# Another placing and another order for the first output tiles of a recurrent mixer: buffers, the engine that splits the output weights, and a third tile in the first group

## What was changed

1. **Buffers.** `yt_first_h/l` hold 8 blocks instead of 10 and lie elsewhere; the rows of tile 0 (126 and 130 KB) lie on space that is free when block 7's `y` is stored. Block 8's rows get `yt_ninth_h/l` of their own. `wo_raw[2]`, `[3]`, `[4]` lie on other space, so that piece 2 waits for `u_done`, piece 3 for `g_done` and piece 4 for `v_done` of the last block.
2. **POOL** makes all five high pieces (`wo_high`), 0 to 2 from `g_done` on, without the wait for block 8's scans, 3 and 4 around `store_y(8)`, and then the low pieces 2 and 3. ScalarE makes none, and VectorE makes the low pieces 0, 1 and 4.
3. **TensorE.** `project_first` takes in tile 2 (its output in banks 3 and 4, its rows of 9 blocks loaded from `b_done` of the last block on). Tile 0 and tile 1 begin one after the other with blocks 0 to 5. The order of `turn_half`, `project_half` and `route` behind it is moved by one tile, and tiles 0 and 1 are turned into banks 0 and 1.
4. **VectorE and ScalarE** follow in new orders for tiles 0 to 3.

The diff, cut; from `low_ready` on only added and kept lines are shown.

```diff
-    wo_raw = [place(f"wo_raw{s}", [P, 2 * D], F32, kb) for s, kb in enumerate((110, 118, 126, 88, 96))]
+    wo_raw = [place(f"wo_raw{s}", [P, 2 * D], F32, kb) for s, kb in enumerate((110, 118, 88, 96, 134))]
...
-    yt_first_h = [place(f"yt_first_h{s}", [P, NB, P], F32R, kb) for s, kb in enumerate((139, 104))]
-    yt_first_l = [place(f"yt_first_l{s}", [P, NB, P], F32R, kb) for s, kb in enumerate((144, 134))]
+    NF1 = NB - 2
+    yt_first_h = [place(f"yt_first_h{s}", [P, NF1, P], F32R, kb) for s, kb in enumerate((126, 142))]
+    yt_first_l = [place(f"yt_first_l{s}", [P, NF1, P], F32R, kb) for s, kb in enumerate((130, 104))]
+    yt_ninth_h = place("yt_ninth_h", [P, 2, P], F32R, 82)
+    yt_ninth_l = place("yt_ninth_l", [P, 2, P], F32R, 83)
...
+    out_banks = lambda t: (3, 4) if t == 2 else ((0, 1), (2, 7))[t % 2]
+    turn_bank = lambda t, half: half if t < 2 else 4 + half
...
+            sp.wait_ge(sem["ada_done"], N_ADA)
+            for i in range(2):
+                load_wo(i)
+            sp.wait_ge(sem["y_stored"], 32 * (NB - 2))
+            for part in range(2):
+                first_load(0, part)
+            sp.wait_ge(sem["u_done"], NB)
+            sp.wait_ge(sem["wg_l_ready"], NB)
+            load_wo(2)
             sp.wait_ge(sem["router_ready"], 1)
             sp.dma_start(router[:, :, 0:E], router_w[0].rearrange("(k p) e -> p k e", p=P)).then_inc(sem["late_loaded"], 16)
-
-            def first_load(t, part, lo, hi, loaded):
-                dst = (yt_first_h, yt_first_l)[part][t]
-                sp.dma_start(dst[:, lo:hi, :].bitcast(F32), y_scr[part, t, :, lo:hi, :]).then_inc(loaded, 16)
+            sp.wait_ge(sem["g_done"], NB)
+            load_wo(3)
...
-            sp.wait_ge(sem["y_stored"], 32 * (NB - 2))
             sp.wait_ge(sem["gate_done"], 12 * NB)
             for part in range(2):
-                first_load(0, part, 0, NB - 2, sem["yt_first_loaded"])
-            first_load(1, 0, 0, NB - 2, sem["yt_second_loaded"])
+                first_load(1, part)
             sp.wait_ge(sem["v_done"], 2 * NB)
-            first_load(1, 1, 0, NB - 2, sem["yt_second_loaded"])
+            load_wo(4)
             sp.wait_ge(sem["y_stored"], 32 * (NB - 1))
             for t in range(2):
                 for part in range(2):
-                    first_load(t, part, NB - 2, NB - 1, sem["yt_ninth_loaded"])
+                    ninth_load(t, part)
+            sp.wait_ge(sem["b_done"], 2 * NB)
+            for part, dst in enumerate((yt_h, yt_l)):
+                sp.dma_start(dst[0][:, 0:NB - 1, :].bitcast(F32), y_scr[part, 2, :, 0:NB - 1, :]).then_inc(sem["yt_loaded_a"], 16)
...
-            pool.wait_ge(sem["g_done"], NB)
-            pool.wait_ge(sem["scan_done"], 2 * (NB - 1))
-            for i in range(2):
-                if i == 1:
-                    pool.wait_ge(sem["y_done"], NB - 1)
-                    pool.wait_ge(sem["y_stored"], 32 * (NB - 2))
-                    pool.wait_ge(sem["y_h_ready"], NB - 2)
-                    nc.gpsimd.tensor_scalar(y_h[:], y[:], 1.0, 0.0, ALU.mult, ALU.add).then_inc(sem["y_h_ready"], 1)
+            def wo_high(i):
                 pool.wait_ge(wo_loaded[i], 16)
                 nc.gpsimd.tensor_scalar(act_h[:, 2 * i * D:(2 * i + 2) * D], wo_raw[i][:], 1.0, 0.0, ALU.mult, ALU.add
                                         ).then_inc(sem["wo_h_ready"], 1)
+
+            pool.wait_ge(sem["g_done"], NB)
+            for i in range(3):
+                wo_high(i)
+            pool.wait_ge(sem["y_done"], NB - 1)
+            pool.wait_ge(sem["y_stored"], 32 * (NB - 2))
+            pool.wait_ge(sem["y_h_ready"], NB - 2)
+            nc.gpsimd.tensor_scalar(y_h[:], y[:], 1.0, 0.0, ALU.mult, ALU.add).then_inc(sem["y_h_ready"], 1)
+            wo_high(3)
             store_y(NB - 2)
+            wo_high(4)
+            for i in range(2, 4):
+                cols = slice(2 * i * D, (2 * i + 2) * D)
+                pool.wait_ge(sem["wo_h_ready"], i + 1)
+                nc.gpsimd.tensor_tensor(act_l[:, cols], wo_raw[i][:], act_h[:, cols].bitcast(F32), ALU.subtract
+                                        ).then_inc(sem["wo_l_by_pool"], 1)
             store_y(NB - 1)
...
-                    for i in range(2, NB // 2):
-                        act.wait_ge(wo_loaded[i], 16)
-                        copy(act_h[:, 2 * i * D:(2 * i + 2) * D], wo_raw[i][:]).then_inc(sem["wo_h_last"], 1)
...
-            wo_low(2)
             low_y(NB - 1)
-            wo_low(3)
             wo_low(4)
...
+            residual(2, 0)
+            residual(2, 1)
             keep_turned(0)
-            residual(2, 0)
-            keep_part(0)
-            residual(2, 1)
-            keep_turned(1)
             find_rstd(2)
             scale_rows(2)
+            keep_part(0)
+            residual(3, 0)
+            keep_turned(1)
             keep_part(1)
-            residual(3, 0)
+            residual(3, 1)
             keep_turned(2)
-            keep_part(2)
-            residual(3, 1)
             find_rstd(3)
             scale_rows(3)
+            keep_part(2)
...
+            def low_ready(n):
+                if n // 2 in (2, 3):
+                    pe.wait_ge(sem["wo_l_by_pool"], n // 2 - 1)
+                else:
+                    pe.wait_ge(sem["wo_l_ready"], min(n // 2 + 1, 3))
+
             def project_first():
 
+                def parts(t, n):
+                    if n == NB - 1:
+                        return [yy[:, t * P:(t + 1) * P] for yy in (y_h, y_l)]
+                    if t == 2:
+                        return [yy[0][:, n, :] for yy in (yt_h, yt_l)]
+                    if n == NB - 2:
+                        return [yy[:, t, :] for yy in (yt_ninth_h, yt_ninth_l)]
+                    return [yy[t][:, n, :] for yy in (yt_first_h, yt_first_l)]
+
+                def high(t, n):
+                    pe.wait_ge(sem["wo_h_ready"], n // 2 + 1)
+                    yh, yl = parts(t, n)
                     for half in range(2):
+                        mm(out_bank(t, half), yh, wo_h[:, n, half_cols[half]], start=(n == 0), stop=False)
                     for half in range(2):
+                        mm(out_bank(t, half), yl, wo_h[:, n, half_cols[half]], start=False, stop=False)
+
+                def low(t, n, last=False):
+                    low_ready(n)
+                    yh, yl = parts(t, n)
+                    for half in range(2):
+                        ins = mm(out_bank(t, half), yh, wo_l[:, n, half_cols[half]], start=False, stop=last)
+                        if last:
+                            ins.then_inc(sem["proj_done"], 1)
+
+                pe.wait_ge(sem["yt_first_loaded"], 32)
+                pe.wait_ge(sem["conv_done"], 6 * NB)
+                for n in range(6):
+                    high(0, n)
+                pe.wait_ge(sem["yt_second_loaded"], 32)
+                pe.wait_ge(sem["sig_done"], 12 * NB)
+                for n in range(6):
+                    high(1, n)
+                for n in range(6, NB - 2):
                     for t in range(2):
+                        high(t, n)
+                for n in range(4):
+                    for t in range(2):
+                        low(t, n)
                 pe.wait_ge(sem["yt_ninth_loaded"], 64)
                 for t in range(2):
+                    high(t, NB - 2)
+                for n in range(4, NB - 2):
+                    for t in range(2):
+                        low(t, n)
+                pe.wait_ge(sem["yt_loaded_a"], 32)
+                pe.wait_ge(sem["gelu_done"], NB)
+                for n in range(NB - 1):
+                    high(2, n)
+                for n in range(NB - 2):
+                    low(2, n)
                 pe.wait_ge(sem["y_l_ready"], NB)
                 for t in range(2):
+                    high(t, NB - 1)
                 for t in range(2):
+                    low(t, NB - 2)
+                    low(t, NB - 1, last=True)
+                high(2, NB - 1)
+                low(2, NB - 2)
+                low(2, NB - 1, last=True)
...
+            def route_first():
+                pe.wait_ge(sem["gate5_ready"], 2)
+                pe.wait_ge(sem["router_ready"], 5)
+                mm(bank(6)[:, 2 * P:2 * P + E], ones_row[:], shift_sum[:], start=True, stop=True)
+                route(0)
+
             project_first()
             for j in range(2):
+                spread(2 + j, bank(5 + j))
             pe.wait_ge(sem["late_loaded"], 16)
+            for t in range(2):
+                turn_half(t, 0)
+                turn_half(t, 1)
+                project_half(3, t, {4: route_first, 8: lambda: add_parts(0)} if t == 0 else route_under(1))
+            for half in range(2):
+                turn_half(2 + half, 0)
+                turn_half(2 + half, 1)
+                project_half(4, half, route_under(2 + half))
+            turn_half(4, 0)
+            for t in range(5, NT):
```

(55 more changed lines are left out.)

64 lines of the change are left out of this document (13 added, 51 removed).

## The program it belongs to

```python
z_lat = h_lat @ w_in                                  # 1024 x 2560: g (1280) and u (1280)
u = centred_dwconv(u)                                 # 4 taps along a row of the grid
for d, reverse in enumerate((False, True)):
    r, i = sigmoid(u @ w_a[d] + b_a[d]), sigmoid(u @ w_x[d] + b_x[d])    # block diagonal, 10 blocks of 128
    log_a = -8 * r * softplus(-lam[d])
    y = y + diag_scan(exp(log_a), sqrt(-expm1(2 * log_a)) * (i * u), h_end, reverse)
x = x + gate2 * ((gelu(g) * y) @ w_out)               # 1024 x 1280 @ 1280 x 1024: the output projection
h = modulate(rms_norm(x), ...)                        # then router, top-k, experts, final norm
```

## The kernel as it stood

| | |
|---|---|
| runs shown | 3, median 1684.53 us (1684.43 to 1685.65) |
| profiled execution, first to last instruction | 1683.0 us |
| the median's distance from that span | 1.5 us, what lies around the instructions |
| TensorE busy in the span | 1623.3 us (96%) |
| VectorE, ScalarE, POOL busy | 1374.6, 1208.4, 219.0 us |

### Its profile

How to read it: one execution, slowest core, us unless ns; L and a number is a source line. 1 busy time by engine, 2 the same in 40 slices (tenths; PEclk the granted TensorE clock), 3 DMA queues, 4 the chain that set the end, 5 groups by cost and what they waited for, 6 DMA issues and landing times.

```text
span 1683.0 us, 21964 instructions
## 1 busy us (share of the span) xinstructions
PE 1623.3 (96%) x7933; PEld 1337.4 (79%) x7933; DVE 1374.6 (82%) x1091; ACT 1208.4 (72%) x1091; POOL 219.0 (13%) x154
## 2 busy tenths in 40 slices
PE   4999999998999899999999999999999999999995
PEld 2787888786788788888888888888888888888884
DVE  4587888789435699889899888898988988988896
ACT  4688888886113287877778778777787777877774
POOL 1300000002003111020210201202102021020010
PEclk8999999998999999999999999999999999999998
DMA  9233533434658399999999999999999999999995
GB/s 369 83 96 119 174 119 119 139 125 152 213 201 353 117 379 368 394 369 408 379 365 408 373 401 380 361 408 377 379 401 362 406 382 359 414 369 390 386 356 219
DMA packets 107655, 512.08 MB, mean 304 GB/s; under 512 B 11434, under 2 KB 37704, under 8 KB 56400
## 3 DMA queue, kind: packets, MB, share of 16 engines
q1 hardware_dynamic: 99712, 483.31, 73.7%
q0 software_dynamic: 7632, 27.92, 5.9%
q10 hardware_dynamic: 256, 0.08, 0.0%
HBM read 479.76 MB, written 31.52 MB: 304 GB/s over the span
## 4 chain that ended last, share of the span: by engine, by line
PE 89%; DVE 5%; DMA 2%; ACT 1%; issue 1%; SPq 0%; POOL 0%; ACTq 0%; DVEq 0%; POOLq 0%
PE psum L1668 14%; PE psum L1670 14%; PE psum L1676 14%; PE psum L1722 7%; PE psum L1729 7%; PE psum L1724 7%; PE psum L1371 6%; PE psum L1372 5%; PE psum L1373 5%; PE psum L1488 2%; PE psum L1709 2%; PE psum L1489 2%; PE psum L1490 2%; DMA xbuf<-in_x_dram 1%; PE psum L1384 1%
## 5 line engine op out<-in xcount | busy, mean ns | idle before, releaser
L1257 DVE TENSOR_TENSOR part_l<-raw,part_h 128x2048 fp32r<-128x2048 f32 x381 | 849.8, 2288 | 58.2 <-ACT part_h L606 57.3
L606 ACT ACTIVATE part_h<-raw 128x2048 fp32r<-128x2048 f32 x384 | 720.7, 1917 | 155.6 <-PE psum L1676 85.0
L1668 PE MATMUL psum<-part_h,xgT_h 128*128 128x512 f32 x1024 | 284.5, 395 | 1.2 <-DVE xgT_l L1320 1.2
L1670 PE MATMUL psum<-part_h,xgT_l 128*128 128x512 f32 x1024 | 280.1, 390 | 0.0
L1676 PE MATMUL psum<-part_l,xgT_h 128*128 128x512 f32 x1024 | 279.8, 390 | 0.0
L1670 PEld LDWEIGHTS psum<-part_h,xgT_l 128*128 128x128 f32 x1024 | 192.8, 188 | 40.8
L1676 PEld LDWEIGHTS psum<-part_l,xgT_h 128*128 128x128 f32 x1024 | 192.5, 188 | 40.8
L1668 PEld LDWEIGHTS psum<-part_h,xgT_h 128*128 128x128 f32 x1024 | 189.2, 189 | 38.1 <-DVE xgT_l L1320 1.4
L1722 PE MATMUL psum<-part_h,hidT_h 128*128 128x512 f32 x512 | 157.7, 389 | 1.7 <-DVE hidT_l L1269 1.7
L1724 PE MATMUL psum<-part_h,hidT_l 128*128 128x512 f32 x512 | 157.6, 389 | 0.0
L1729 PE MATMUL psum<-part_l,hidT_h 128*128 128x512 f32 x512 | 136.8, 389 | 0.0
(11 more groups left out here) (283 smaller groups left out, 2220.3 us busy)
## 6 DMA issues: line engine op xcount, KB each, us to landing
raw<-in_exp_w_gate_dram SPq DMA_DIRECT2D x128, 1024.0 KB, 6.7
raw<-in_exp_w_up_dram SPq DMA_DIRECT2D x128, 1024.0 KB, 6.0
raw<-in_exp_w_down_dram SPq DMA_DIRECT2D x128, 1024.0 KB, 8.8
ada_piece<-in_ada_w_dram SPq DMA_DIRECT2D x16, 1024.0 KB, 6.3
ada_buf<-in_ada_w_dram SPq DMA_DIRECT2D x8, 1024.0 KB, 12.3
u_raw<-in_a_w_in_dram SPq DMA_DIRECT2D x10, 512.0 KB, 3.7
g_raw<-in_a_w_in_dram SPq DMA_DIRECT2D x10, 512.0 KB, 8.5
y_scr<-y_h POOLq DMA_DIRECT2D x10, 512.0 KB, 3.8
```

The costliest lines, as they stand in the source:

```text
L606: return nc.scalar.activation(dst, src, ACT.Identity)
L1257: v.tensor_tensor(part_l[slot][:], raw[slot][:], part_h[high][:].bitcast(F32), ALU.subtract).then_inc(sem["part_l_ready"], 1)
L1668: mm(dst, xgT_h[slot][:, i, :], wh[:, f, :], start=(i == 0), stop=False)
L1670: mm(dst, xgT_l[slot][:, i, :], wh[:, f, :], start=False, stop=False)
```

## Timing with the edit

Slower: a run takes 0.7% more time than it did.

The changed kernel takes 1695.76 us (median of 4 runs, 1694.51 to 1696.79), the kernel before 1684.48 beside it (4 runs, 1684.05 to 1685.65). The ratio is 1.007, 95% interval 1.0058 to 1.0082: **11.3 us slower**, inside the forecast's range. The profiled execution took 1696.70 us.

What follows compares the result with a forecast made beforehand. TensorE was taken to bound the kernel, waiting on VectorE's chain of blocks 8 and 9. Losses of 28.3 us after against 13 before gave +15 us on 1684.5, so 1699.5 us; range 1688 to 1703.

Steps and rivals of the forecast that it cites:

- POOL and VectorE take turns: Blocks 8 and 9: each engine waits for the other's instruction to end; VectorE's chain grows by 14.3 us.
- Scans are held: VectorE's block 8 scans: no row showed it; assumed 1.7 us for each POOL copy, 5.1 us for three.
- the case: The main forecast for the whole kernel: 1699.5 us, by itself 1696 to 1703, chance 0.63.
- scans are not held: Rival, block 8: y(8) ends 5.1 us earlier, low 1's wait shrinks as much; 1694.5 us, chance 0.13.
- the subtractions hold little: Rival, VectorE's chain: 9.1 us shorter, one slow stretch goes, about 11 us less; 1688.5 us, chance 0.07.
- low 1: TensorE in project_first waits 8.0 us for low piece 1, to 413.5, with a slow stretch behind it.
- tile 2's rows: TensorE in project_first waits 4.1 us for these rows, asked for at b(9), plus 2.2 for the clock.
- scaling of `x`: Behind project_first, TensorE waits 2.4 us for residual(1,0)'s scaling, needed by tile 3's first half.
- the wait for h2T: TensorE at route(0) waits 5.8 us, less 0.5 of router work, for VectorE's later copy; 2.2 for the clock.
- three slow-clock stretches: TensorE loses 2.2 us each behind the waits for low 1, tile 2's rows and h2T: 6.6 us.
- a fourth stretch: TensorE's clock: within the case's two to four stretches, yet also named under the worse outcome above 1703, chance 0.05.
- the 13 of before: TensorE around the last mixer block before the change: 9.0 us of waits plus 2.2 and 1.8 of slow clock.

Runs made afterwards that it cites:

- kernel 1: The changed kernel with POOL's two subtractions cut to 8 of 2048 columns; 1685.84 us, 9.9 under the changed kernel.
- Kernel 2: The changed kernel with POOL's first three high copies cut to 8 of 2048 columns; 1690.13 us, 5.6 under the changed kernel.
- 6: Kernel 5 with high pieces 3 and 4 on ScalarE and low products of blocks 0 to 3 ahead of high ones of 6 and 7; 1676.55 us.
- 7: Kernel 6 with high piece 2 on ScalarE too, and TensorE's order moved with it; 1679.25 us.
- 5: Kernel 4 with low pieces 2 and 3 on VectorE behind y_l(9), their products later, and keep_part(0) ahead of tile 2's second half; 1680.54 us.
- 3: The changed kernel with VectorE's keep_turned(0) ahead of tile 2's residual; 1693.06 us, 2.7 under the changed kernel.
- 4: Kernel 3 with tile 1's residual also ahead of tile 0's norm on VectorE; 1689.10 us, 6.7 under the changed kernel.

## Afterwards

### Why the prediction was right, and where its sizes were off

**POOL and VectorE take turns: right, and shown.** The chain was to grow by 14.3 us. The end of b(9) against the end of the last gate product is 406.59 - 387.25 = 19.3 us before and 419.53 - 386.33 = 33.2 after: 13.9. The end of y(8) came 2.86 us behind that point before and 392.63 - 386.33 = 6.3 after: 3.4 later, where 3.5 was put. With the subtractions cut away the two long instructions lose 8.7 of the 9.06 that I had put, and with the copies cut away the scans lose 5.0 of the 5.1.

**Scans are held: the unknown was chosen rightly.** No row of before told it, and the trace decides it, not the time: at 1695.76 us the result lies 0.2 under the 1696 to 1703 that the case was given by itself, 3.7 from its 1699.5 and only 1.3 from the 1694.5 of the rival "scans are not held". By the number alone that rival would have looked better. The rivals "scans are not held" and "the subtractions hold little" are out by experiments 1 and 2. What each of them would save, 5.1 and about 11 us, comes close to what the experiments measured as a whole: 5.6 and 9.9.

**TensorE's waits, term by term.** Piece 3 high 0.8, measured 0.88; low 0 1.1, measured 0.76; low 1 8.0, measured 7.52; tile 2's rows 4.1, measured 3.42 (the load took 4.88 us, where 5.5 was put); scaling of `x` 2.4, measured 2.44. With the wait for h2T that is 18.3 us, where 21.7 were put.

**Mis-sized: the wait for h2T,** "5.8, less 0.5". It was 3.33. VectorE was as late as forecast: residual(0,0) starts at 441.20 and the copy to `h2T` at 456.88, 15.7 us behind it, exactly the 13.0 + 2.7 that were put. TensorE came later: it reached the wait at 457.62 - 3.33 = 454.3, 13.1 us behind residual(0,0), where 454.5 - 443.9 = 10.6 and the 0.5 were put. Behind the 2.4 us wait the clock fell a fourth time, and the 15 matmuls ahead took 1.7 us more, which shortens the wait and doesn't add to it. It is a step that I left out: I let the clock fall behind the two long waits and behind the wait for h2T, but not behind the one for `x`.

**Mis-sized: the clock,** "three slow-clock stretches at 2.2 = 6.6". There were four, and 7.4 in all. The first cost 1.6 and not 2.2, for the clock was down from 408.7 on and TensorE stood until 412.41. The one behind tile 2's rows cost 1.5 because it was short: it began only when TensorE was at work again, and lasted from about 425.8 to 429.2. The forecast spoke of a fourth stretch twice, inside the case's own range ("from two to four") and as a mishap that leads above 1703. It came, and the shorter wait for h2T behind it paid for nearly all of its 1.7 us, so the second reading was wrong.

**The sum.** Lost after: 18.3 + 7.4 = 25.7 us, where 28.3 was put; less the 13 of before it is 12.7. The traces laid side by side at the first transposes of tile 4 (478.19 and 490.67 us) give 12.5, and 0.9 more for a start that was 0.9 us earlier: 13.4, of which the terms leave 0.7 open. So the forecast's 15 was 2 too large. The rest, down to 11.3, lies in how single executions differ: 0.9 in that start (the last gate product ends anywhere from 385.99 to 387.48 us in the nine profiled executions), 0.5 between tile 4 and the end, 0.7 between the profiled execution and the median.

**Open.** Kernel 2's spread of 7 us goes with the mean granted clock of its executions, 0.989 in the fastest and 0.984 in the slowest; why the clock falls more in some than in others was not settled, nor all of the 2.7 us between 6 and 7. What a clock that never fell in this stretch would give was not tried.

### What to carry to other kernels

An idle engine is not free when the engine on the critical path has to take turns with it. Where that engine always has its next instruction ready, and reads two SBUF tensors with it, add what each instruction of the helper takes, in full, to the chain before you count what it takes over. Here two subtractions that VectorE makes in 2.28 us each held it for 4.32 and 4.37 us when POOL made them: moved off VectorE, they cost it nearly twice what they had cost on it. The same work on VectorE behind the chain, and the copies on ScalarE, gave the gain (experiments 5 and 6). Work under a chain must be work whose inputs are made by somebody who doesn't hold that chain up.

### What the runs showed of the hardware

Scans (`TENSOR_TENSOR_SCAN` with two SBUF inputs) are held by POOL like other two-input instructions: 2.39 and 0.68 us for 128x256, 3.92 and 2.32 for 128x1024. The Trainium skill, page "SBUF — State Buffer", section "Who interferes with whom", gives the rule for a DVE instruction with two SBUF inputs beside a GpSimd one that reads SBUF; these numbers bear it out for scans.

A tiny instruction waits its turn too. In kernel 1 POOL's two subtractions of 128x8 stand in its timeline as one row from 404.17 to 407.80:

```profile
404.17 3.63 POOL L549 TENSOR_TENSOR act_l<-wo_raw,act_h 128x8 fp32r<-128x8 f32 x2
```

It ends 0.06 us behind the end of `act_l` (405.46 + 2.28 = 407.74). I read it so that the second of them waited for the whole of the long one ahead; the row doesn't part the two.

Behind waits of TensorE of 2.4 and 3.3 us the granted clock fell to half here (0.50 at 450 us, 0.82 on the way up at 463), and beside the 7.5 us wait it stood at 0.50 before the engine had anything to do. The three shorter waits, 3.4, 2.4 and 3.3 us, cost 1.5, 1.7 and 2.6 us more in clock. But the length of the wait by itself doesn't tell whether a fall comes. In kernels 1 and 5 TensorE waits equally long for low piece 1 and then makes the same eight matmuls:

```profile
407.80 3.27 PE L1544 MATMUL psum<-act_l,yt_first_h 128*128 128x512 f32 x8 [3.20 <-DVE act_l L1050]
409.24 2.10 PE L1538 MATMUL psum<-act_l,yt_first_h 128*128 128x512 f32 x8 [3.19 <-DVE act_l L1043]
```

In the first the granted clock falls at about 408.6 and is 0.50 over 409 to 411 us; in the second it is 1.00 throughout. For tile 2's rows 2.8 and 3.1 us in kernels 3 and 4 were followed by no fall, 2.2 us in kernel 2 by one. That such falls set two executions of one kernel some us apart fits the clocks of kernel 2's executions, but wasn't tested.
